# The opening of a transformer kernel: another order of loads, of squares and of the first products

### What is the reference?

```python
def _rmsnorm(x, g):
    y = x * rsqrt(mean(x * x, axis=-1) + 1e-6)
    return y * g

h = _rmsnorm(hres, norm_g[0, 0])       # hres: 16 meta tokens + 512 tokens, 1024 wide
qkv = einsum('bld,de->ble', h, w_in)   # 24 blocks of 128 output columns
lam = exp(sum(lv[0] * lv[1])) - exp(sum(lv[2] * lv[3])) + lam_init   # needed by the softmax difference
```

### What does the change do?

The order of the loads changes: 65 columns of the vectors, row 0, the first weights, the first two 128-column parts of the constants, rows 1 to 7, the second weights, and then the rest of the vectors and of the constants. The squares of the eight rows get a place each: four in `negs`, two in `kT`, two in `vT`. ACT makes those of the even rows and DVE those of the odd ones. DVE, not POOL, makes the low part of weight blocks 0 and 1. PE multiplies 14 times with zeros before the constants are in, takes block 0's products by row, and sums the squares in three runs: rows 0 to 2 behind the products of row 3, rows 3 to 5 behind those of row 6, rows 6 and 7 behind those of row 7. Block 1 follows as a whole. ACT's first activation is a Sqrt in place of a Square, and the step of `lam` that waited for the Exp moves to turn 2.

```diff
--- before.py
+++ after.py
@@ -236,6 +236,7 @@
         PO = whole.enter_context(nc.psum_tensor("PO", [P, BANK], F32))
         PV = whole.enter_context(nc.psum_tensor("PV", [P, BANK], F32))
 
+        vec2_loaded = sem("vec2_loaded"); dist_loaded = sem("dist_loaded"); odd_ready = sem("odd_ready")
         vec_loaded = sem("vec_loaded"); con_loaded = sem("con_loaded")
         con2_loaded = sem("con2_loaded"); mat_loaded = sem("mat_loaded")
         h_loaded = [sem(f"h_loaded{k}") for k in range(KT)]
@@ -315,6 +316,10 @@
                 lead += (n - lead) // 4 * 4
             for j in range(lead, n):
                 body(b0 + j, j, (b0 + j) % 4)
+
+        def first_square(k):
+
+            return negs[:, k // 2, k % 2] if k < 4 else (kT, vT)[k // 2 - 2][:, k % 2]
 
         def tile(buf, j, cols):
 
@@ -427,16 +432,15 @@
             def load_first(b):
                 sp.dma_start(raw[:, b], weights[b]).then_inc(w_loaded[b], 16)
 
-            sp.dma_start(vec[:], vecs).then_inc(vec_loaded, 16)
+            sp.dma_start(vec[:, 0:V_SUBLN], vecs[:, 0:V_SUBLN]).then_inc(vec_loaded, 16)
+            load_rows(0)
             load_first(0)
-            load_rows(0)
-            load_rows(1)
-            sp.dma_start(con[:, 0:C_BLK], consts[:, 0:C_BLK]).then_inc(con_loaded, 16)
-            for k in range(2, 5):
+            sp.dma_start(con[:, 0:C_DIST], consts[:, 0:C_DIST]).then_inc(con_loaded, 16)
+            for k in range(1, KT):
                 load_rows(k)
             load_first(1)
-            for k in range(5, KT):
-                load_rows(k)
+            sp.dma_start(vec[:, V_SUBLN:], vecs[:, V_SUBLN:]).then_inc(vec2_loaded, 16)
+            sp.dma_start(con[:, C_DIST:C_BLK], consts[:, C_DIST:C_BLK]).then_inc(dist_loaded, 16)
             sp.dma_start(con[:, C_BLK:], consts[:, C_BLK:]).then_inc(con2_loaded, 16)
             sp.dma_start(mat[:], mats).then_inc(mat_loaded, 16)
 
@@ -462,7 +466,10 @@
                 nc.gpsimd.tensor_tensor(wlo[:, s], raw[:, s % 2], whi[:, s].bitcast(F32), ALU.subtract)\
                     .then_inc(lo_ready, 1)
 
-            done = 0
+            pool.wait_ge(lo_ready, 2)
+            low(2, 2, 2)
+            low(3, 3, 3)
+            done = 4
             for b in (B_MLP[0], B_CI, B_MLP[1], B_IN2):
                 blocks(pool, done, b - done, low)
                 done = b + HELD
@@ -627,20 +634,20 @@
 
 
             act.wait_ge(oss_set, 7)
-            nc.scalar.activation(warm[:], eps_t[:, 0:1], ACT.Square)
+            nc.scalar.activation(warm[:], eps_t[:, 0:1], ACT.Sqrt)
             act.wait_ge(vec_loaded, 16)
-            split(0, 0)
             for k in range(KT):
                 act.wait_ge(h_loaded[k], 16)
-                if k in (4, 6):
-                    split(k // 2 - 1, k // 2 - 1)
                 nc.scalar.activation(xh[:, k], hres[:, k], ACT.Copy, scale=gain(0, 0, k)).then_inc(x_hi, 1)
-                if k >= 2:
-                    act.wait_ge(sq_used, k - 1)
-                nc.scalar.activation(sq[:, k % 2], hres[:, k], ACT.Square).then_inc(sq_ready, 1)
+                if k == 0:
+                    split(0, 0)
+                if k % 2:
+                    nc.scalar.activation(first_square(k - 1), hres[:, k - 1], ACT.Square).then_inc(sq_ready, 1)
+            split(1, 1)
+            split(2, 2)
             stat_root(0, ALL)
 
-            act.wait_ge(con_loaded, 16)
+            act.wait_ge(dist_loaded, 16)
             act.wait_ge(lam_prod, 2)
             nc.scalar.activation(lamd[:, 2:4], lamd[:, 0:2], ACT.Exp).then_inc(lam_exp, 1)
 
@@ -1031,22 +1038,22 @@
             nc.vector.memset(o_sc[:, :, 0, :], 0.0).then_inc(oss_set, 1)
             nc.vector.memset(prob[:, 0, 1, 0:META], 0.0).then_inc(oss_set, 1)
             dve.wait_ge(oss_set, 7)
-            dve.wait_ge(vec_loaded, 16)
+            for k in range(KT):
+                low_x(0, 0, 0, k, ALL)
+                if k == 0:
+                    low_w(0)
+                if k % 2:
+                    nc.vector.tensor_tensor(first_square(k), hres[:, k], hres[:, k], ALU.mult).then_inc(odd_ready, 1)
+            low_w(1)
+            dve.wait_ge(vec2_loaded, 16)
             lam = vec[:, V_LAM:V_LAM + 256].rearrange("p (a b n) -> p a b n", a=2, b=2)
             for a in range(2):
                 nc.vector.tensor_tensor_reduce(lamt[:, a, :], lam[:, a, 0, :], lam[:, a, 1, :], 1.0, 0.0, ALU.mult,
                                                ALU.add, lamd[:, a:a + 1]).then_inc(lam_prod, 1)
             nc.vector.tensor_scalar(gsub[:], vec[:, V_SUBLN:V_SUBLN + 1], 1.0 - LAM_INIT, None, ALU.mult)\
                 .then_inc(lam_ready, 1)
-            for k in range(KT):
-                low_x(0, 0, 0, k, ALL)
             stat_recip(0, ALL)
-            dve.wait_ge(lam_exp, 1)
-
-            nc.vector.tensor_scalar(lamd[:, 4:5], lamd[:, 3:4], lamd[:, 2:3], -LAM_INIT, ALU.subtract, ALU.add)\
-                .then_inc(lam_ready, 1)
             dve.wait_ge(rstd_ready, 1)
-            dve.wait_ge(lam_ready, 2)
             _, pos = where(ALL)
 
 
@@ -1085,6 +1092,11 @@
 
             for s in range(TURNS):
                 cur = tiles(s)
+                if s == 2:
+                    dve.wait_ge(lam_exp, 1)
+                    nc.vector.tensor_scalar(lamd[:, 4:5], lamd[:, 3:4], lamd[:, 2:3], -LAM_INIT, ALU.subtract, ALU.add)\
+                        .then_inc(lam_ready, 1)
+                    dve.wait_ge(lam_ready, 2)
                 if s % 3 == 1 and turned_head(s) is not None:
                     head_low(turned_head(s))
                 for n in cur:
@@ -1382,10 +1394,13 @@
 
                 if k == 0 and s >= 1:
                     pe.wait_ge(rms_ready, stat_count(s - 1, half))
-                pe.wait_ge(sq_ready, sq_base(s) + KT * (half or 0) + k + 1)
+                if s == 0:
+                    pe.wait_ge(odd_ready if k % 2 else sq_ready, k // 2 + 1)
+                else:
+                    pe.wait_ge(sq_ready, sq_base(s) - KT // 2 + KT * (half or 0) + k + 1)
                 for t0, t1_, p0, p1 in part(cols, half):
                     if s == 0:
-                        squares = sq[:, k % 2, t0:t1_]
+                        squares = first_square(k)[:, t0:t1_]
                     else:
                         r, o = square_slot(k, half)
                         squares = t1[:, r, o:o + t1_ - t0]
@@ -1410,11 +1425,12 @@
 
             last_of = [None]
 
-            def some(to, w, ks, hi, lo, off, pieces):
+            def some(to, w, ks, hi, lo, off, pieces, qs=range(3)):
 
                 for k in ks:
                     ws = slice(k * P, k * P + P)
-                    for q, (wt, xt) in enumerate(((whi, hi), (whi, lo), (wlo, hi))):
+                    for q in qs:
+                        wt, xt = ((whi, hi), (whi, lo), (wlo, hi))[q]
                         for t0, t1_, p0, p1 in pieces:
                             last_of[0] = nc.tensor.matmul(to[:, p0:p1], wt[:, w, ws], xt[:, k, t0 - off:t1_ - off],
                                                           start=k == 0 and q == 0, stop=k == KT - 1 and q == 2)
@@ -1481,19 +1497,17 @@
                     rows(j, range(3 if j == HELD else 0, KT), 1)
                     last_of[0].then_inc(block_done, 1)
 
-            def product(b0, n, ready, first, hi, lo, cols, off, stat=None, lead=False, start=None, end=None, skip=0):
+            def product(b0, n, ready, first, hi, lo, cols, off, start=None, end=None, skip=0):
 
                 def body(b, j, s, lead=False):
                     begin(b)
                     for k in range(KT):
                         if lead:
                             pe.wait_ge(ready, first + k + 1)
-                            if stat is not None:
-                                stat_tile(stat, k, cols)
                         some(G[s % 2], s, [k], hi, lo, META if hi is x2h else off, block_part(cols))
                     last_of[0].then_inc(block_done, 1)
                 if n == 1:
-                    body(b0, 0, b0 % 4, lead)
+                    body(b0, 0, b0 % 4)
                     return
                 if start is not None:
                     first_blocks(start, b0, hi, lo, cols)
@@ -1607,9 +1621,30 @@
                 if ks[-1] == HEADS - 1:
                     last_of[0].then_inc(block_done, 1)
 
+            pe.wait_ge(oss_set, 4)
+            for _ in range(14):
+                nc.tensor.matmul(PV[:, 0:P], aT[:, 0, 0], aT[:, 1, 0], start=True, stop=True)
             pe.wait_ge(con_loaded, 16)
-            product(B_QKV, 1, x_ready, 0, xh, xl, ALL, 0, 0, lead=True)
-            for s in range(1, TURNS):
+            for k in range(KT):
+                pe.wait_ge(x_ready, k + 1)
+                if k == 0:
+                    pe.wait_ge(hi_ready, 1)
+                    some(G[0], 0, [0], xh, xl, 0, part(ALL), range(2))
+                    continue
+                if k == 1:
+                    pe.wait_ge(lo_ready, 1)
```

(12 more changed lines are left out.)

### What does the profiler show before the change?

How to read it: one execution, slowest core, us unless ns; L and a number is a source line. 1 busy time by engine, 2 the same in 40 slices (tenths; PEclk the granted TensorE clock), 3 DMA queues, 4 the chain that set the end, 5 groups by cost and what they waited for, 6 DMA issues and landing times.

```text
span 1645.5 us, 31409 instructions
## 1 busy us (share of the span) xinstructions
PE 1566.9 (95%) x12656; PEld 1404.8 (85%) x12656; DVE 785.6 (48%) x1368; ACT 620.9 (38%) x1135; POOL 530.4 (32%) x235
## 2 busy tenths in 40 slices
PE   7999998999999999999999999999999989999895
PEld 6898988999999999999989888888889867777764
DVE  4444443744232231565446642332316799566655
ACT  5566664443232232432224532322324534433321
POOL 3222222044444444134430344444441244450010
PEclk9999999999999999999999999999999999999998
DMA  5121121222222322222222222323222222200001
GB/s 183 53 65 52 53 65 52 65 90 90 90 91 93 99 92 90 78 77 90 91 88 78 77 90 93 100 90 100 92 92 76 64 81 87 90 16 3 3 27 51
DMA packets 35401, 125.66 MB, mean 76 GB/s; under 512 B 3920, under 2 KB 4048, under 8 KB 35280
## 3 DMA queue, kind: packets, MB, share of 16 engines
q1 hardware_dynamic: 35280, 123.90, 23.5%
HBM read 121.79 MB, written 2.10 MB: 75 GB/s over the span
## 4 chain that ended last, share of the span: by engine, by line
PE 70%; DVE 11%; issue 2%; ACT 2%; DVEq 0%; ACTq 0%
PE G L1419 59%; PE G L1689 3%; PE ST L1689 2%; PE ST L1392 2%; PE PV L1689 1%; PE PO L1689 1%; DVE rstd L867 1%; DVE acc L1323 1%; DVE wlo L906 1%; DVE t L1173 0%; DVE z L1176 0%; DVE m L926 0%; ACT rms L535 0%; DVE z L1165 0%; PE PO L1419 0%
## 5 line engine op out<-in xcount | busy, mean ns | idle before, releaser
L462 POOL TENSOR_TENSOR wlo<-raw,whi 128x1024 fp32r<-128x1024 f32 x209 | 507.1, 2427 | 1073.7 <-ACT whi L511 632.9
L1419 PE MATMUL G<-xh,whi 128*128 128x258 f32 (+3 forms) x1504 | 372.0, 310 | 11.7 <-DVE t L1012 6.9
L1419 PE MATMUL G<-xl,whi 128*128 128x258 f32 (+3 forms) x1504 | 358.6, 301 | 0.0
L1419 PE MATMUL G<-xh,wlo 128*128 128x258 f32 (+3 forms) x1504 | 356.8, 300 | 0.0
L1419 PE MATMUL G<-ah,whi 128*128 128x256 f32 (+2 forms) x1024 | 278.5, 313 | 4.7 <-DVE al L1148 2.9
L1419 PE MATMUL G<-al,whi 128*128 128x256 f32 (+2 forms) x1024 | 276.9, 311 | 0.0
L1419 PE MATMUL G<-ah,wlo 128*128 128x256 f32 (+2 forms) x1024 | 276.9, 311 | 0.0
L521 ACT ACTIVATE whi<-raw 128x1024 fp32r<-128x1024 f32 x112 | 118.7, 1060 | 418.8 <-PE G L1419 414.7
L1419 PEld LDWEIGHTS G<-xh,whi 128*128 128x128 f32 x1504 | 244.4, 189 | 30.5 <-issue 11.5
L1419 PEld LDWEIGHTS G<-xh,wlo 128*128 128x128 f32 x1504 | 244.9, 189 | 9.7
L1419 PEld LDWEIGHTS G<-xl,whi 128*128 128x128 f32 x1504 | 243.8, 189 | 10.7
(11 more groups left out here) (306 smaller groups left out, 2021.0 us busy)
## 6 DMA issues: line engine op xcount, KB each, us to landing
raw<-weights_dram SPq DMA_DIRECT2D x225, 512.0 KB, 3.5
hres<-xT_dram SPq DMA_DIRECT2D x8, 264.0 KB, 6.2
out_dram<-hres SPq DMA_DIRECT2D x8, 256.0 KB, 2.1
con<-consts_dram SPq DMA_DIRECT2D x1, 512.0 KB, 7.4
mat<-mats_dram SPq DMA_DIRECT2D x1, 512.0 KB, 8.2
con<-consts_dram SPq DMA_DIRECT2D x1, 392.0 KB, 5.7
vec<-vecs_dram SPq DMA_DIRECT2D x1, 203.0 KB, 2.5
```

What stands on the lines that cost most here:

```text
L462: nc.gpsimd.tensor_tensor(wlo[:, s], raw[:, s % 2], whi[:, s].bitcast(F32), ALU.subtract)\
L1419: last_of[0] = nc.tensor.matmul(to[:, p0:p1], wt[:, w, ws], xt[:, k, t0 - off:t1_ - off], start=k == 0 and q == 0, stop=k == KT - 1 and q ...
```

### What were the times without the change?

| | us |
|---|---|
| time, median of 3 runs | 1647.27 (1646.14 to 1649.56) |
| the profiled execution: its own time | 1647.33 |
| the profiled execution: its span | 1645.5 |
| PE busy | 1566.9 (95%) |
| DVE busy | 785.6 (48%) |
| ACT busy | 620.9 (38%) |
| POOL busy | 530.4 (32%) |

### What did the forecast say?

PE was taken to bound the opening: fourth row ready at 11.1, then 3.6 + 7.2 + 5.8, ending at 27.7 against 31.3. That is 3.6 us less: 1647.27 - 3.6 = 1643.7 us, range 1641.7 to 1646.0.

### Did it help?

The edit hardly moved the run time (-0.28%).

| | before | after |
|---|---|---|
| time, median of 10 runs, us | 1647.43 (1646.14 to 1650.37) | 1643.0 (1640.23 to 1645.92) |
| ratio, with 95% interval | | 0.9972 (0.9964 to 0.998) |
| profiled execution: its own time, us | 1647.33 | 1643.93 |
| profiled execution: span, us | 1645.5 | 1642.1 |
| start of the first score product, us | 32.94 | 29.53 |

A forecast was written before the change was run, and what follows sets the result against it.

The forecast's parts named there:

- PE is the limit of the opening: Opening from the fourth row: PE sets the pace, with products 3.6, squares 7.2 and block 1 5.8 us.
- the earlier start and the full pace: Opening: fourth row ready at 11.1 and zero products keeping PE's pace full, so block 1 ends 3.6 us earlier.
- route to a slower end: VectorE stretched by GpSimd, or third weights late and PE waiting past block 2's old start: about 1649 us; slower 0.05.
- The start: First weights and row: one low part took 2580 ns, not 762, from GpSimd's 2.35 us overlap; new low weights end at 8.1.
- The sum: Opening: fourth row ready at 11.1, then 3.6, 7.2 and 5.8 us of PE work, ending at 27.7; 3.6 us less.
- The pace: PE's opening: zero products should keep the pace full; if they do not, about 1.4 us returns, giving 1645.1.
- Carried to the end: Behind the opening: everything starts earlier by the 3.6 us, as attention turns are bound by PE and latencies between engines.
- The hidden table load: ACT in the opening: the table load that goes was hidden; no gain was counted for it.

### Why the prediction came out, and what it left out

**The cause.** The opening, up to the first score product, ends 3.41 us earlier, and what lies behind it is nearly the same; that is the gain. Three parts of the change were each put back alone in the new kernel and read at that product. The old place of ACT's high parts of the second and third weights costs 4.24 us (with them ahead of rows 4 and 6, rows numbered from 0, the kernel took 1649.0 us, no faster than the old one), the low parts of the weights on GpSimd cost 2.04, and leaving out the zero products costs 1.16. The three overlap and do not add up. The largest is the first. ACT takes its work in order, and the third weights land at about 17.8 us, so with them ahead of row 6 PE waits 3.24 us there; for the second weights, ahead of row 4, it waits 0.88. In the old kernel they had landed at about 17.4, ACT took them at 17.88, and row 6 could not have come more than about 0.5 us sooner. Zero products alone in the old kernel gained exactly 0; with the third weights' high part moved behind row 7 as well, they gained 2.18. That move took two things away at once: the wait for the weights, and GpSimd's low part of the same weights beside row 6's low part. In the old kernel the two were not separated. The new order of the loads and the places of the squares were not put back alone either, so their share is not shown; with only the weights' low part moved in the old kernel, PE's first product waited for the constants until 8.30.

**PE is the limit of the opening.** Half right. The prediction took it that from PE's first product on, the rest follows at PE's own cost. In the new kernel it does, from the fourth row on. In the old kernel a second limit lay right beside PE's and showed next to no wait: the third weights, then row 6's high part, then its low part stretched by GpSimd, which was ready at 22.16; PE took it at 22.21. Of the change's steps the prediction priced the earlier start and the full pace, and passed over the move of the high parts. In the old kernel, where they had not moved, the full pace alone gained 0, and a start 1.48 us earlier gained 0.41. Its route to a slower end named late weights, but where block 2 of the products uses them, behind the opening, while the place where they could bite was row 6. This is what its mechanism lacked; the sum came out because the diff did move them, and that is luck as far as this step goes.

**The start.** The prediction took a low part of 2580 ns to be one of the first rows', stretched by GpSimd's 2.35 us for the first weights. The cause holds, but two rows were taken for one. The first row's took 2.14 us; the 2580 ns are row 6's, beside another low part of GpSimd's:

```profile
19.00 2.60 POOL L462 TENSOR_TENSOR wlo<-raw,whi 128x1024 fp32r<-128x1024 f32 x1 [0.88 <-ACT whi L511]
19.58 2.58 DVE L874 SCALAR_TENSOR_TENSOR xl<-hres,vec,xh 128x528 fp32r<-128x528 f32 x1 [0.22 <-ACT xh L637]
```

With the weights' low part on VectorE in the old kernel, the two first rows' parts took 1.61 us together. The Trainium skill, "SBUF — State Buffer", section "Who interferes with whom", says that a VectorE instruction with two SBUF inputs contends with a GpSimd instruction that reads SBUF, over a pair of ports that is an exclusive lock, and that the order of issue decides who blocks. The old trace agrees: the low part that began at 7.38 ended at 9.52, 0.57 us after GpSimd's 6.60 to 8.95. The prediction put the start of the first weights' high part at 5.8 and the end of their low part at 8.1; they were 6.17 and 8.48.

**The sum.** The fourth row was forecast ready at 11.1, and its low part ended at 11.14. Two errors cancelled here: the weights' low part ended 0.4 us late, and VectorE's next instructions start closer than their durations say (8.40, 9.09, 9.70). The forecast's own terms, 8.1 + 3 x 0.76 + 0.65, add up to 11.0. The fourth row's products began at 11.36. From there to the start of block 1 at 21.95 PE took 10.59 us for five rows of products and eight squares; 10.8 was forecast. The split of this was off, as the squares took 0.8 us a row and not 0.9, and the products 0.8 and not 0.72, but their sum was right. Block 1 was forecast to end at 27.7, and by 24 pairs of 0.24 us from 21.95 it ended at 27.8. The gain of 3.6 us compares with 3.41 at the first score product and with 4.4 (3.3 to 5.9) in the medians.

**The pace.** The prediction said that the zero products should keep it full, and they did: with them the first pairs that wait for nothing start 0.24 us apart, without them 0.44. It said that without them 1.4 us would return; at the first score product it was 1.16, since PE waits for rows there anyway. In time the kernel without them is 0.9991 (0.9981 to 1.0002) of the old one where the full change is 0.9972 (0.9964 to 0.998). That is about 3 us apart, but the two intervals allow anything from 0.2 to 6, so it is not shown to be more than 1.16. PE's slow stretch at the start lasted 3.2 us in the old kernel, 5.5 in the new one without zero products and 5.3 in the old one with the weights' low part on VectorE, so a single trace may not show its usual price.

**Carried to the end.** The gain was said to pass whole through the attention turns. From the first score product to the first reciprocal behind these turns it was 265.73 us before and 266.04 after. Further on the two profiled executions drift by 2 us and back (the next 972.39 us became 970.45, the last 363.15 became 364.81), at a mean granted clock of 0.988 and 0.986. Such drift is as large as some parts of the change, so the parts were read at the first score product.

**The hidden table load.** The prediction said that the table load of ACT, 1.28 us, was hidden, so that its going gains nothing. Right: in the new kernel ACT waits 3.46 us for the sums before the root, so the load would have had room.

### What carries over to other kernels?

An instruction of an in-order engine that waits for a transfer holds everything behind it, and the waits of a profile show this limit only once the rest is faster: an instruction that starts just after its data lands has no wait beside it. The DMA's issue and landing show it: 17.4 against 17.88 here. Before an opening is sped up, write down when each transfer lands and who asks for it, and put what is needed late behind what is needed now. When a gain is smaller than the run-to-run spread, compare one instruction's start behind the change.

### What did the runs show of the hardware?

- PE's products ran at half pace for 3.2 to 5.5 us from their first: 3.2, 5.3 and 5.5 in three traces with real products, and about 5.4 with zeros (the spacing of the zero products changed near 6.7 us, from a start at 1.29). The granted clock of these stretches is given as 1.00 all the same, so the pace has to be read from start to start of the products: 0.44 us for two of 264 columns on average against 0.24, that is 1.2 GHz against 2.4. Products with zeros counted as work for this, as the real ones behind them ran at the full pace from 7.37 on. The Trainium skill, "TensorE: Matmul & The Clock Gate", section "What's actually happening", says that the throttled state is the default and that activity releases it; the traces agree.
- With low parts back on GpSimd, a stretch of 2.70 us with PE busy for 0.87 and then 0.90 us of work at full pace were followed by 3.24 us at a granted clock of 0.50, and this time the column showed it. A longer wait, 3.24 us at row 6 with ACT's high parts back ahead of the rows, had no such effect on the products behind it, which stayed 0.24 us apart. What makes the difference was not tried.
- In these traces VectorE's low part of a row never ended before a GpSimd low part that had begun before it. It ended 0.56 to 0.57 us after GpSimd's in all three such places of the old kernel (8.95 and 9.52, 18.12 and 18.68, 21.60 and 22.16), and 0.57 after it with the weights' low parts put back on GpSimd.
- Moving 1.22 us of work for each block onto VectorE, busy for 48% of the span where GpSimd is for 32%, paid: its own low parts no longer met GpSimd's 2.35 us, and putting the work back cost 2.04 us at the first score product.
